# Inverting the recurrent layer's triangular tiles: six levels on TensorE, or substitution on VectorE up to blocks of 32 and two levels on TensorE

**Trace summary.** How to read it: one execution, slowest core, us unless ns; L and a number is a source line. 1 busy time by engine, 2 the same in 40 slices (tenths; PEclk the granted TensorE clock), 3 DMA queues, 4 the chain that set the end, 5 groups by cost and what they waited for, 6 DMA issues and landing times.

```text
span 1594.2 us, 24080 instructions
## 1 busy us (share of the span) xinstructions
PE 1518.2 (95%) x10225; PEld 1375.3 (86%) x10225; DVE 943.5 (59%) x1186; ACT 715.1 (45%) x972; POOL 162.2 (10%) x140
## 2 busy tenths in 40 slices
PE   7999899999999998998999999999999998999997
PEld 5787888998799988988988799878998797779986
DVE  4665645555555547985445855557555675575554
ACT  5654545444444433743312444434444366444441
POOL 3001000000100002231211200002000122320000
PEclk9999999999999999999999999999999998999999
DMA  8634636566476664530002566656565472266662
GB/s 285 219 122 155 212 93 211 173 199 191 152 228 191 190 190 144 174 120 1 1 1 65 192 187 191 187 169 211 173 200 196 136 234 81 67 198 185 187 195 67
DMA packets 121611, 254.12 MB, mean 159 GB/s; under 512 B 8041, under 2 KB 33825, under 8 KB 121249
## 3 DMA queue, kind: packets, MB, share of 16 engines
q1 hardware_dynamic: 117200, 237.07, 47.9%
q0 software_dynamic: 4304, 15.51, 3.1%
HBM read 251.50 MB, written 1.05 MB: 158 GB/s over the span
## 4 chain that ended last, share of the span: by engine, by line
PE 83%; DVE 9%; ACT 4%; DMA 2%; issue 1%; POOL 0%; DVEq 0%; ACTq 0%; POOLq 0%
PE ps L1629 80%; DVE xres L1054 2%; DVE wl L1040 2%; DMA raw<-in_w_in 1%; PE ps L2056 1%; ACT wh L528 1%; DVE st L1109 1%; PE ps L1721 1%; DVE st L1057 1%; ACT bsa L538 1%; DVE xl L1048 1%; PE ps L1742 0%; DVE st L1051 0%; DMA gb<-in_g_mix_pre 0%; ACT xh L535 0%
## 5 line engine op out<-in xcount | busy, mean ns | idle before, releaser
L1040 DVE TENSOR_TENSOR wl<-raw,wh 128x1024 fp32r<-128x1024 f32 x448 | 573.1, 1290 | 438.6 <-ACT wh L528 436.6
L528 ACT ACTIVATE wh<-raw 128x1024 fp32r<-128x1024 f32 x448 | 469.8, 1058 | 490.7 <-PE ps L1629 430.6
L1629 PE MATMUL ps<-xh,wh 128*128 128x256 f32 x1792 | 504.8, 282 | 3.0 <-DVE xl L1048 3.0
L1629 PE MATMUL ps<-xl,wh 128*128 128x256 f32 x1792 | 502.5, 280 | 0.0
L1629 PE MATMUL ps<-xh,wl 128*128 128x256 f32 x1792 | 502.4, 280 | 0.0
L1629 PEld LDWEIGHTS ps<-xh,wh 128*128 128x128 f32 x1792 | 339.2, 189 | 6.2 <-DVE xl L1048 3.6
L1629 PEld LDWEIGHTS ps<-xl,wh 128*128 128x128 f32 x1792 | 339.0, 189 | 0.3
L1629 PEld LDWEIGHTS ps<-xh,wl 128*128 128x128 f32 x1792 | 339.0, 189 | 0.0
L1629 PE MATMUL ps<-wh,fhh 128*128 128x512 f32 x440 | 171.2, 389 | 0.0
L1629 PE MATMUL ps<-wl,fhh 128*128 128x512 f32 x440 | 171.2, 389 | 0.0
L1629 PE MATMUL ps<-wh,fhl 128*128 128x512 f32 x440 | 171.2, 389 | 0.0
(11 more groups left out here) (333 smaller groups left out, 1653.2 us busy)
## 6 DMA issues: line engine op xcount, KB each, us to landing
raw<-in_ffn_w_gate SPq DMA_DIRECT2D x88, 512.0 KB, 3.9
raw<-in_ffn_w_up SPq DMA_DIRECT2D x88, 512.0 KB, 3.8
raw<-in_ffn_w_down SPq DMA_DIRECT2D x88, 512.0 KB, 3.6
raw<-in_w_out SPq DMA_DIRECT2D x24, 512.0 KB, 3.6
raw<-in_w_gate SPq DMA_DIRECT2D x22, 512.0 KB, 3.7
raw<-in_w_up SPq DMA_DIRECT2D x22, 512.0 KB, 3.8
raw<-in_w_down SPq DMA_DIRECT2D x22, 512.0 KB, 4.1
raw<-in_rwkv_w_in SPq DMA_DIRECT2D x22, 512.0 KB, 4.3
```

Of the source, the lines that this page charges most:

```text
L528: act.activation(wh[:, i % NH, :], raw[:, i % NR, :], ACT.Copy).then_inc(act_done.new(("hi", i)), 1)
L1040: dve.tensor_tensor(wl[:, i % NH, :], raw[:, i % NR, :], wh[:, i % NH, :].bitcast(F32), ALU.subtract).then_inc(dve_done.new(("lo", i)), 1)
L1629: return pe.matmul(o, l, r, start=start, stop=stop, skip_group_check=True)
```

**Old kernel.**

- median of three runs: 1594.26 us
- profiled execution, its own time: 1595.55 us
- span of the profiled execution: 1594.2 us
- TensorE busy in the span: 1518.2 us
- VectorE busy: 943.5 us
- ScalarE busy: 715.1 us
- GpSimd busy: 162.2 us
- first product of `gram_a`: at 702.08 us
- first product behind the loop: at 822.38 us

**Task.**

```python
def step(state, inp):
    r_t, w_t, k_t, v_t, kk_t, b_t = inp
    sa = jnp.einsum('bhij,bhj->bhi', state, kk_t)
    state = (state * w_t[:, :, None, :] - sa[..., :, None] * b_t[..., None, :]
             + v_t[..., :, None] * k_t[..., None, :])
    return state, jnp.einsum('bhij,bhj->bhi', state, r_t)
```

**Change tried.** Only the inversion and the order of the work around it change.

- `gram_a` now makes one product a tile (24 matmuls instead of 48), in three groups of eight tiles, all ahead of everything else. VectorE masks four tiles in one operation.
- ScalarE copies the four 32x32 diagonal blocks of each tile (96 blocks) to `by_row`, 32 partitions at a time. A VectorE transpose turns it so that each partition holds one block, 32x32 numbers in its free dimension (`by_tile`).
- `substitute(j)`, j = 0 to 30, is forward substitution on all 96 blocks at once, in 31 steps: VectorE multiplies column j of the block (the n = 31 - j numbers below the diagonal, each repeated m = j + 1 times) with row j of the inverse, n x m products, and adds them to the rows below. Each of the two operations waits for the one before.
- A second VectorE transpose and four copies of ScalarE put the inverted blocks on the diagonal of `XI`, which GpSimd has set to zero.
- The levels are those from blocks of 32 to 64 and from 64 to 128: `NI` is 12 and `level(i)` is (4 + i // 6, i % 6).
- The memory attention, the transposes and the hats now stand before the loop. `one` is split into `one_x` (maximum) and `one_p` (reciprocal and scaling); heads 0 and 1 and the maxima of heads 2 and 3 stand between the first transpose and `substitute(0)`, the scaling of heads 2 and 3 behind `substitute(11)`. The loop's fills are `bv`, `gram_b` and `x_start`.
- GpSimd gets three small memsets before the projection is scaled and one of `XI` (128x3072) behind its last piece of v. The banks of `turned_p` and `two` change.

```diff
-NI = 36
+NI = 12
...
+FILL = [("bv", q) for q in range(3)]
 FILL += [("gram_b", g, par) for g in range(3) for par in range(2)] + [("x_start", 0), ("x_start", 1)]
-FILL = {i + 4: f for i, f in enumerate(FILL)}
+FILL = {i: f for i, f in enumerate(FILL)}
...
+        AP = xf[:, :, :].rearrange("p a n -> p (a n)")[:, 0:3072].rearrange("p (m t) -> p m t", t=P)
+
+        strip = [slice(32 * i, 32 * i + 32) for i in range(4)]
+        by_row, by_tile, inverse = junk[:, :], gb[:, 0, :], gb[:, 1, :]
+        inverse_by_row, product = by_tile, junk
+
+        def in_tile(a, at_, rows_, cols_):
+
+            return bass.AP(a.tensor, a.offset + at_, [list(a.ap[0]), list(rows_), list(cols_)])
...
+            pool.memset(by_row[:, C7:1024], 0.0).then_inc(pool_done.new(("by_row0",)), 1)
+            pool.memset(inverse, 0.0).then_inc(pool_done.new(("unit0",)), 1)
+            pool.wait_ge(*pool_done.by("unit0"))
+            pool.memset(inverse[:, 0:1024:33], 1.0).then_inc(pool_done.new(("unit",)), 1)
...
+            pool.wait_ge(*dve_done.by("kp"))
+            pool.wait_ge(*pool_done.by("zt", 16))
+            pool.memset(XI, 0.0).then_inc(pool_done.new(("xi0",)), 1)
...
+            act.wait_ge(*dve_done.by("gram", 2, 1))
+            for i in range(4):
+                copy(by_row[strip[i], 0:C7].rearrange("p (m t) -> p m t", t=32), AP[strip[i], :, strip[i]], "by_row", i)
+            one("r", 0)
+            one("r", 1)
+            for q in range(2):
+                turned("v_t0", q, 2 + q, NB[q], Vtm[:, 0, :])
+            one("r", 2)
+            one("r", 3)
+            for q in range(2):
+                turned("v_t1", q, 2 + q, NB[q], Vtm[:, 1, :])
+            for h in (0, 2):
+                turned_p("r", h)
+                turned_p("r", h + 1)
+                two("r", h)
+                two("r", h + 1)
+            act.wait_ge(*pool_done.by("xi0"))
+            act.wait_ge(*dve_done.by("inverse_by_row"))
+            for i in range(4):
+                copy(XI[strip[i], :, strip[i]], inverse_by_row[strip[i], :].rearrange("p (i m) -> p m i", m=32)[:, 0:24, :], "xi", i)
+            for q in range(2):
+                turned("nb_t", q, 6 + q, NB[q], nbT)
+            for q in range(2):
+                turned("kh_t", q, 6 + q, NB[q], khT)
...
             def gram_a(g):
-                dve.wait_ge(*act_done.by("xi", g))
                 for par in range(2):
-                    pv = ps[4 + 2 * (g % 2) + par][:, :].rearrange("p (a k t) -> p a k t", a=2, k=2)
                     dve.wait_ge(*pe_done.by("gram", g, par))
-                    tt(APg(g)[:, par::2, :], pv[:, 0, :, :], C(K_SL, P).unsqueeze(1).to_broadcast([P, 2, P]), ALU.mult,
-                       "ap", g, par)
-                    dve.copy_predicated(XIg(g)[:, par::2, :], M_(K_M1).unsqueeze(1).to_broadcast([P, 2, P]),
-                                        pv[:, 1, :, :]).then_inc(dve_done.new(("gram", g, par)), 1)
+                    tt(AP[:, 8 * g + par:8 * g + 8:2, :], four((4, 6, 0)[g] + par),
+                       C(K_SL, P).unsqueeze(1).to_broadcast([P, 4, P]), ALU.mult, "gram", g, par)
+
+            def substitute(j):
+
+                n, m = 31 - j, j + 1
+                of = product[:, 0:n * m].rearrange("p (i c) -> p i c", c=m)
+                below = in_tile(inverse, 32 * m, [32, n], [1, m])
+                if j:
+                    dve.wait_ge(*dve_done.by("inverse", j - 1))
+                tt(of, in_tile(by_tile, 33 * j + 1, [1, n], [0, m]), in_tile(inverse, 32 * j, [0, n], [1, m]),
+                   ALU.mult, "product", j)
+                dve.wait_ge(*dve_done.by("product", j))
+                tt(below, below, of, ALU.add, "inverse", j)
+
+            def one_x(h):
+                _, _, _, _, _, banks, *_ = MEMS["r"]
+                dve.wait_ge(*pe_done.by("one", "r", h))
+                reduce(mem_st(h, 0), pair(banks[h % 2]), ALU.max, "mx", "r", h)
+                dve.wait_ge(*dve_done.by("mx", "r", h))
+                ts(mem_st(h, 2), mem_st(h, 0), -0.125, None, ALU.mult, ALU.bypass, "nm", "r", h)
+
+            def one_p(h):
+                dve.wait_ge(*act_done.by("e", "r", h, 1))
+                dve.reciprocal(mem_st(h, 6), mem_st(h, 4)).then_inc(dve_done.new(("rc", "r", h)), 1)
+                dve.wait_ge(*dve_done.by("rc", "r", h))
+                for tb in range(2):
+                    ts(rpb[:, h, tb, :], rpb[:, h, tb, :], mem_st(h, 6)[:, tb:tb + 1], None, ALU.mult, ALU.bypass,
+                       "p", "r", h, tb)
...
-            gram_a(0)
-            gram_a(1)
+            for g in range(3):
+                gram_a(g)
+            one_x(0)
+            one_x(1)
+            stt(Kk[:, :, :], BV[:, :, :], 1.0, Kk[:, :, :], ALU.add, ALU.mult, "k1")
+            for i in range(4):
+                dve.wait_ge(*act_done.by("by_row", i))
+            dve.wait_ge(*pool_done.by("by_row0"))
+            dve.transpose(by_tile, by_row.rearrange("p (m j) -> p j m", j=32)).then_inc(dve_done.new(("by_tile",)), 1)
+            one_p(0)
+            one_p(1)
+            one_x(2)
+            one_x(3)
+            dve.wait_ge(*dve_done.by("by_tile"))
+            dve.wait_ge(*pool_done.by("unit"))
+            for j in range(12):
+                substitute(j)
+            one_p(2)
+            one_p(3)
+            for j in range(12, 31):
+                substitute(j)
+            dve.wait_ge(*dve_done.by("inverse", 30))
+            dve.transpose(inverse_by_row, inverse).then_inc(dve_done.new(("inverse_by_row",)), 1)
+            dve.wait_ge(*pool_done.by("bonus"))
+            dve.wait_ge(*act_done.by("e1"))
+            tt(Rr[:, :, :], Rr[:, :, :], w2, ALU.mult, "r")
+            tt(Kk[:, :, :], Kk[:, :, :], w1, ALU.mult, "kh")
...
             def gram_a(g):
-                ck, h0 = g // 3, 4 * (g % 3)
-                if g >= 2:
-                    pe.wait_ge(*dve_done.by("gram", g - 2, 1))
-                for k in range(2):
-                    for j, (a, b) in enumerate(((KK, AA), (AA, KK))):
-                        for par in range(2):
-                            at_, c = H(h0 + 2 * k + par, ck), j * T + k * P
-                            last = mm(ps[4 + 2 * (g % 2) + par][:, c:c + P], a[at_], b[at_], True, True)
-                            if (k, j) == (1, 1):
-                                last.then_inc(pe_done.new(("gram", g, par)), 1)
+
+                for n in range(4):
+                    for par in range(2):
+                        ck, h = divmod(8 * g + 2 * n + par, 12)
+                        last = mm(four((4, 6, 0)[g] + par)[:, n, :], KK[H(h, ck)], AA[H(h, ck)], True, True)
+                        if n == 3:
+                            last.then_inc(pe_done.new(("gram", g, par)), 1)
...
-                if i >= 2:
-                    pe.wait_ge(*act_done.by("ti", i - 2))
-                pe.wait_ge(*(dve_done.by("xi", i - 6) if lv else dve_done.by("gram", g, 1)))
+                pe.wait_ge(*(act_done.by("ti", i - 2) if i >= 2 else dve_done.by("gram", 2, i)))
+                pe.wait_ge(*(dve_done.by("xi", i - 6) if i >= 6 else act_done.by("xi", 3)))
...
+            for g in range(3):
+                gram_a(g)
+            pe.wait_ge(*dve_done.by("gram", 1, 1))
+            ones("r", 0)
+            pe.wait_ge(*pool_done.by("zt", 16))
+            for q in range(2):
+                tiles_turned("v_t0", Vv, 0, q, 2 + q)
+            pe.wait_ge(*act_done.by("e", "r", 1, 1))
+            ones("r", 2)
+            for q in range(2):
+                pe.wait_ge(*act_done.by("v_t0", q))
+                tiles_turned("v_t1", Vv, 1, q, 2 + q)
+            pe.wait_ge(*act_done.by("e", "r", 3, 1))
+            for h in (0, 2):
+                if h:
+                    pe.wait_ge(*act_done.by("pT", "r", 0))
+                turned_p("r", h)
+                if h:
+                    pe.wait_ge(*act_done.by("pT", "r", 1))
+                turned_p("r", h + 1)
+                if h:
+                    pe.wait_ge(*act_done.by("two", "r", 0))
+                two("r", h)
+                if h:
+                    pe.wait_ge(*act_done.by("two", "r", 1))
+                two("r", h + 1)
+            pe.wait_ge(*act_done.by("pT", "r", 2))
+            tiles_turned("nb_t", AA, 0, 0, 6)
+            pe.wait_ge(*act_done.by("two", "r", 2))
+            tiles_turned("nb_t", AA, 0, 1, 7)
+            pe.wait_ge(*dve_done.by("kh"))
+            for q in range(2):
+                pe.wait_ge(*act_done.by("nb_t", q))
+                tiles_turned("kh_t", Kk, 0, q, 6 + q)```

How instructions move, at the two places that matter. First VectorE, from the last weight piece (`wl`) on. Before, the masks (`xf<-ps,cst`) and the entries beside the diagonal (`rga<-cst,ps`) alternate, and the first level's work follows:

```order
L1040 TENSOR_TENSOR wl<-raw,wh 128x1024 [waits act_done] x2
L1048 TENSOR_TENSOR xf<-ps,cst 128x2x128 [waits pe_done,act_done]
L1439 COPY_PREDICATED rga<-cst,ps 128x2x128
```

(2 more changed lines are left out.)

104 lines of the change are left out of this document (18 added, 86 removed).

**Estimate beforehand.** TensorE's own instructions were taken to limit the levels. The new chain reaches step 0 at 751.4; 41.7 us of loop and 1.7 of cold clock end it at 794.8 instead of 822.4, 27.6 less: 1566.7 us, range 1559 to 1580.

**Outcome.** The kernel now needs 1.6% less time.

The kernel after takes 1570.68 us (median of four runs, 1567.86 to 1572.59), the kernel before beside it 1595.76 (1592.65 to 1597.68). The ratio is 0.9836 with a 95% interval of 0.9817 to 0.9854: 25.1 us less by the medians, where 27.6 were forecast. The run in the profile took 1572.59 us; its span is 1571.2.

What follows compares the result with a forecast made beforehand.

Steps and rivals of the forecast that it cites:

- the first transpose: VectorE ahead of the substitution: priced at 1.2 us, double at worst, hidden either way in GpSimd's time.
- substitution without the heads in it: VectorE's 62 dependent operations: 12.0 us fixed plus 11.4 for 10,912 numbers at the dense price, together 23.4 us.
- second transpose: VectorE behind the substitution: 0.16 us plus 1024 numbers at 1.043 ns, 1.2 us, ending at 745.9.
- copies into `XI`: ScalarE's four copies reading every 32nd number: 3.4 us dense, 6.8 if a number costs double; 4.0 taken.
- step 0: First step of TensorE's remaining loop: begins at 751.4, behind the last transposes of k; 2.19 us at full clock.
- loop, with the cold clock: TensorE's remaining twelve steps and end: 41.7 us, plus 1.7 for the cold clock.
- the wait on GpSimd: Ahead of the substitution: VectorE's scalings are held until GpSimd's two long operations (2.75 and 3.42 us) end, about 717.0.
- the cold clock: TensorE at the loop's start, after idling most of 40 us: 3.5 us at 1.2 GHz, 1.7 us lost.
- rival A: Numbers cost double in VectorE's patterns: 11.4 us more, plus 2.8 on ScalarE's copies, 1580.9; chance 0.14 for more than half.
- My alternative: Ahead of the substitution: VectorE's pieces slip through between GpSimd's operations, so it starts 3.5 us earlier.
- Rival B: TensorE's clock stays at 1.2 GHz through the loop: 83.4 us instead of 41.7, kernel slower at 1606.7; chance 0.04.
- Rival C: Behind the loop, late weights, scaled x or gains take the gain back: 1594 us; chance 0.03.

Runs made afterwards that it cites:

- e1: The kernel after without the 62 VectorE operations of the substitution (doesn't compute the model): stage 79.08 us, kernel 1553.16 us.
- e3: The kernel after with ten unused products of 512 columns keeping TensorE busy ahead of the loop: stage 92.47 us, kernel 1567.1 us.
- e4: The kernel after with GpSimd's two long operations behind the first substitution step instead of behind `k1`: stage 99.16 us, kernel 1573.3 us.
- e2: The kernel after with the hop moved to the second transpose's output, so ScalarE's copies into `XI` read densely: stage 92.57 us, kernel 1566.0 us.
- e7: The kernel after with substitution only to blocks of 16 and three levels on TensorE (18 loop steps): stage 92.38 us, kernel 1566.4 us.

**Why the prediction was right, and where it was off.**

Counted from the stage's start:

| step | forecast | measured |
|---|---|---|
| masks end | 5.1 | 4.9 |
| `k1` ends | 8.6 | 8.3 |
| `substitute(0)` | 17.6 | 17.0 |
| substitution without the heads in it | 23.4 | 23.2 |
| last sum ends | 42.6 | 41.7 |
| second transpose | 1.2 | 1.25 |
| copies into `XI` | 4.0 | 6.2 |
| step 0 starts | 49.3 | 51.3 |
| loop, with the cold clock | 43.4 | 43.9 |
| stage | 92.7 | 95.2 |

**The mechanism was right.** The stage's length is not the old one less what TensorE lost in work: it is the new chain in front of the loop, laid out from its start. The order of the pieces, the wait on GpSimd and the cold clock at step 0 came as written, and e1, e3 and e4 show each of them by itself.

**The substitution** was priced to 1% from two kinds of rows: a fixed 0.193 us for each dependent operation and 1.043 ns a number. The operation of 16x16 numbers took 0.43, not 0.7. So rival A is out in its main term: a repeated input and a sum that hops once a row cost nothing that shows (256 numbers took 0.43 as product and 0.42 as sum).

**The copies into `XI`** are the term that was mis-sized. I took 4.0 between ends of 3.4 and 6.8 because dense rows lay near, though the read is hopping on every number. They took 6.20, near the doubled end, and e2 shows that this read alone made them long (by 2.8 us; moving the hop to the transpose costs 0.7). So rival A was right in its small term, the copies on ScalarE, which it put 2.8 us above my 4.0 (2.2 came), and wrong in its large one.

**The cold clock** costs 2.7 (e3), not 1.7. The loop's steps 0 and 1 lose 2.2, and the last transposes of k, which I had ended before the cold stretch began, lose 0.66 (1.51 against 0.85). I had taken the length of the cold stretch from the earlier trace rows, 3.5 us at 1.2 GHz behind 5.2 us of idleness; here, behind 17.3, it was nearly 6 us of work (granted clock 0.52 from 756.0 to 762.0), and in e7, behind 8.55, between the two. What sets the length was not tested. The copies and the clock are +2.2 and +1.2 against -0.9 from a substitution that ended earlier: the 2.5 us by which the stage is longer than forecast.

**GpSimd.** The first transpose was hidden as forecast, and the scalings were held to 720.68, right behind the end of GpSimd's second operation at 720.53 (14.6 us after the stage's start; 14.9 were forecast). My alternative, that the pieces slip through between GpSimd's two operations, came for one piece only: taken one by one, the first scaling of the pair stands at 716.88 with 0.35 us, across the end of the first operation (717.02), and the second at 717.15 with 3.53. In the kernel before it was one too: the small operation of a maximum at 724.08 took 0.98 and ended with the first operation.

The Trainium skill has a rule for it, on its page SBUF — State Buffer, section Who interferes with whom: the second pair of VectorE's ports is shared with GpSimd and is locked for a whole instruction; `tensor_scalar` can ask for the pair, and an operation with two inputs in SBUF needs its read side. The trace agrees in both kinds (3.80 for the scalings, 2.65 and 3.50 for the sum and product in e4). The six masks, with one input in PSUM, ran at 0.61 each beside the memset of `XI`.

**The Trainium skill's page weighed in the prediction**, Vector Engine (DVE) Microarchitecture Reference, section 5.2, gives 1.73 ns a column where one source hops by 4 KiB on every word. The first transpose took 1.94, which is (1.94 - 0.16) / 1024 = 1.74 ns. The trace agrees: +0.7 us, hidden. By the Trainium skill's rule there for runs of pairs, the first sum, whose 31 numbers lie in 31 rows, should be longer than the last, whose 31 are adjacent: it took 0.21 against 0.19. A price for the odd last number of a longer row doesn't show: 255 numbers took 0.42 to 0.43, as 256 did.

**Rival B** fell: from 762.0 the clock is 1.00 through the loop's transposes and products of 64 columns. The prediction says that the trace disagrees in effect with what it quotes of transposes. That went too far: the steps hold products as well, and no run separates the two. **Rival C** fell: DMA share 0.01 in the loop, and the part behind the stage takes 1.7 us less, not more.

**From the stage to the kernel.** -25.1 in the stage, +3.8 ahead of it, -1.7 behind it make the span's -23.0; the medians, over runs whose clock varies, say -25.1. That they equal the stage's gain is in part chance. The forecast of 1566.7 was 4.0 under the measured median; 2.5 of it are the stage, and the other 1.5 are the median of the kernel before, 1594.26 when the forecast was made and 1595.76 beside the kernel after.
